# Layer 0's feed-forward of a two-layer trunk: a third slot for split weights, helpers one unit further ahead, and the sum of a modulation group three steps after its products

## The diff under test

A third slot (the place of `x_hi` and `x_lo`) joins the ring for `up0` and the first eight `down0` units; ScalarE's and VectorE's split work goes one unit further ahead while it is in use. `vada_total` comes three steps after the step in which VectorE finishes a group's products (before: one step), with the transposes one step behind it. In the list of loads, `in1` 0 and 1 move behind all of `down0`, and `in1` 5 behind ten of its units; `in1` 0 and 1 wait for the release of the third slot's last user.

```diff
-    add("down0", 8, 11, 128)
-    for k, i in enumerate((5, 0, 1)):
-        add("in1", 1, DT, 256, i)
-        add("down0", 2, 11, 128, 8 + 2 * k)
-    add("down0", 2, 11, 128, 14)
+    add("down0", 10, 11, 128)
+    add("in1", 1, DT, 256, 5)
+    add("down0", 6, 11, 128, 10)
+    add("in1", 2, DT, 256)
...
-        total_at_up = {f + 1: n // 4 for f, n in VADA_AT_UP.items() if n % 4 == 3}
-        total_at_down = {m + 1: n // 4 for m, n in VADA_AT_DOWN.items() if n % 4 == 3}
-        columns_at_up = {f + 1: q for f, q in total_at_up.items()}
-        columns_at_down = {m + 1: q for m, q in total_at_down.items()}
+        vada_end = {n // 4: f for f, n in VADA_AT_UP.items() if n % 4 == 3}
+        vada_end |= {n // 4: FT + m for m, n in VADA_AT_DOWN.items() if n % 4 == 3}
+        total_at = {f + min(3, FT + DT - 3 - f): q for q, f in vada_end.items()}
+        columns_at = {f + 1: q for f, q in total_at.items()}
...
-        ring_place = {s: n % SPLIT for n, s in enumerate(ring_units)}
-        former = {s: ring_units[n - SPLIT] for n, s in enumerate(ring_units) if n >= SPLIT}
+        third = lambda name, i: name == "up0" or (name == "down0" and i < 8)
+        ring_place, former = {}, {}
+        last_in = {place: None for place in range(SPLIT)}
+        last_in[SPLIT] = split_index[number[("up0", 0)]]
+        for s in ring_units:
+            places = range(SPLIT + 1 if third(*units[split_units[s]][:2]) else SPLIT)
+            ring_place[s] = min(places, key=lambda p: -1 if last_in[p] is None else last_in[p])
+            if last_in[ring_place[s]] is not None:
+                former[s] = last_in[ring_place[s]]
+            last_in[ring_place[s]] = s
+        x_user = split_units[last_in[SPLIT]]
...
-                        sp.wait_ge(*release[number[("up0", 0)]])
+                        sp.wait_ge(*release[number[("up0", 0)] if u == early[0] else x_user])
...
-                    ahead(f"up{l}", f)
+                    ahead(f"up{l}", f, SPLIT + 1)
...
-                    split_to(min(split_index[number[(f"down{l}", 2 * m + 1)]] + SPLIT, len(split_units)))
+                    ahead(f"down{l}", 2 * m + 1, SPLIT + third("down0", 2 * m + 3))
...
-                        low_share(*(("up0", f + 1) if f < FT - 1 else ("down0", 0)))
+                        low_until(*(("up0", f + 2) if f < FT - 2 else ("down0", f + 2 - FT)))
...
-                    for i in (2 * m + 1, 2 * m + 2):
-                        if i < 2 * DT:
-                            low_share("down0", i)
+                    low_until("down0", min(2 * m + 2 + third("down0", 2 * m + 3), 2 * DT - 1))
```

More of the change, by code:

```diff
@@ L516, in build @@
         jobs = [(kind, j) for kind in ("swa", "mla") for j in range(4)]
-        total_at_up = {f + 1: n // 4 for f, n in VADA_AT_UP.items() if n % 4 == 3}
-        total_at_down = {m + 1: n // 4 for m, n in VADA_AT_DOWN.items() if n % 4 == 3}
-        columns_at_up = {f + 1: q for f, q in total_at_up.items()}
-        columns_at_down = {m + 1: q for m, q in total_at_down.items()}
-        assert max(columns_at_up) < FT and max(columns_at_down) < DT
-        ring_units = [s for s, u in enumerate(split_units) if units[u][:2] not in SEAM_UNITS]
@@ L526, in build @@
-        ring_place = {s: n % SPLIT for n, s in enumerate(ring_units)}
-        former = {s: ring_units[n - SPLIT] for n, s in enumerate(ring_units) if n >= SPLIT}
+        vada_end = {n // 4: f for f, n in VADA_AT_UP.items() if n % 4 == 3}
+        vada_end |= {n // 4: FT + m for m, n in VADA_AT_DOWN.items() if n % 4 == 3}
+        total_at = {f + min(3, FT + DT - 3 - f): q for q, f in vada_end.items()}
+        columns_at = {f + 1: q for f, q in total_at.items()}
+        (total_at_up, total_at_down), (columns_at_up, columns_at_down) = (
+            ({f: q for f, q in at.items() if f < FT}, {f - FT: q for f, q in at.items() if f >= FT})
+            for at in (total_at, columns_at))
@@ new lines, in build @@
+        assert max(columns_at) < FT + DT
+        ring_units = [s for s, u in enumerate(split_units) if units[u][:2] not in SEAM_UNITS]
+        third = lambda name, i: name == "up0" or (name == "down0" and i < 8)
[8 more added lines that the diff above has]
+            last_in[ring_place[s]] = s
@@ L529, in high @@
+        x_user = split_units[last_in[SPLIT]]
         def high(s):
-            return w_hi[ring_place[s]] if s in ring_place else kr_hi if split_units[s] == number[("in1", 4)] else x_hi
+            return (*w_hi, x_hi)[ring_place[s]] if s in ring_place else kr_hi if split_units[s] == number[("in1", 4)] else x_hi
         def low_part(s):
-            return w_lo[ring_place[s]] if s in ring_place else kr_lo if split_units[s] == number[("in1", 4)] else x_lo
+            return (*w_lo, x_lo)[ring_place[s]] if s in ring_place else kr_lo if split_units[s] == number[("in1", 4)] else x_lo
@@ L1330, in split_to, with ahead @@
                     split_at[0] += 1
-            def ahead(name, i, last=None):
-                s = split_index[number[(name, i)]]
-                split_to(min(s + SPLIT, last if last is not None else s + SPLIT))
+            def ahead(name, i, depth=SPLIT):
+                split_to(split_index[number[(name, i)]] + depth)
             def evacuate(ring, key, dst, src, func=ACT.Copy, **kw):
@@ L1922, in vada, with low_until @@
                     ins.then_inc(S["vada_used"], 1)
+                due = [("up0", i) for i in range(2, FT)] + [("down0", i) for i in range(2 * DT)]
+                def low_until(name, i):
+                    while due and number[due[0]] <= number[(name, i)]:
+                        low_share(*due.pop(0))
                 for f in range(FT):
                     if f:
-                        low_share(*(("up0", f + 1) if f < FT - 1 else ("down0", 0)))
+                        low_until(*(("up0", f + 2) if f < FT - 2 else ("down0", f + 2 - FT)))
                     dense.was_read(dve, ("gate", l, f))
```

## The program it belongs to

```python
def adaln(cond, w, b):
    m = jax.nn.silu(cond) @ w + b          # w: 1024 x 6144 for each layer
    ...
    return jnp.split(m, 6, axis=-1)

def swiglu(h, w1, w3, w2):
    return (jax.nn.silu(h @ w1) * (h @ w3)) @ w2
...
        x = x + g1 * out
        h = rms_norm(x, norm2_g[l]) * (1.0 + sc2) + sh2
        x = x + g2 * swiglu(h, ffn_w1[l], ffn_w3[l], ffn_w2[l])
```

## The kernel as it stood

| What | Value |
|---|---|
| median of 3 runs | 681.35 us (680.86 to 689.81) |
| profiled execution: time, span of its slowest core | 682.14 us, 680.3 us |
| spans of the 8 cores | 669.6 to 680.3 us |
| TensorE busy, mean granted clock of the slowest core | 571.4 us (84%), 0.954 |
| VectorE, ScalarE, GpSimd busy | 412.6 us (61%), 229.2 us (34%), 257.9 us (38%) |
| read from HBM | 161.70 MB, 240 GB/s over the span |
| landing of a 1 MB modulation block that ScalarE asked for | 9.6 us (median) |
| up steps, by the first and last uf (L1931) | 281.7 to 434.4 us |

### Profiler output for the unedited kernel

How to read it: one execution, slowest core, us unless ns; L and a number is a source line. 1 busy time by engine, 2 the same in 40 slices (tenths; PEclk the granted TensorE clock), 3 DMA queues, 4 the chain that set the end, 5 groups by cost and what they waited for, 6 DMA issues and landing times. The chain is left out here.

```text
span 680.3 us, 11007 instructions; the slowest of 8 cores (669.6 to 680.3 us)
## 1 busy us (share of the span) xinstructions
PE 571.4 (84%) x4432; PEld 471.4 (69%) x4432; DVE 412.6 (61%) x703; ACT 229.2 (34%) x381; POOL 257.9 (38%) x188
## 2 busy tenths in 40 slices
PE   1559999699998897987989698988979999899562
PEld 0228888599886696986978698888978763565220
DVE  0556889999726868587888887578439353200001
ACT  0027324332456642533333334332454443210100
POOL 0002848668864238243335435456673110000000
PEclk9968999799999999999889989998998999899997
DMA  7999787368469599999979976598873599999990
GB/s 214 306 279 289 236 265 233 101 213 263 151 158 308 164 296 284 233 264 280 269 196 290 283 253 189 140 280 257 234 214 131 134 330 310 300 314 309 324 330 20
DMA packets 136704, 164.02 MB, mean 241 GB/s; under 512 B 6151, under 2 KB 105294, under 8 KB 136398
## 3 DMA queue, kind: packets, MB, share of 16 engines
q1 hardware_dynamic: 125552, 136.78, 67.8%
q10 hardware_dynamic: 11102, 26.54, 12.5%
HBM read 161.70 MB, written 1.61 MB: 240 GB/s over the span
## 5 line engine op out<-in xcount | busy, mean ns | idle before, releaser
L553 POOL TENSOR_TENSOR w<-raw,w 128x512 fp32r<-128x512 f32 x167 | 243.5, 1483 | 285.6 <-ACT w L1328 285.5
L566 PE MATMUL banks<-h_hi,w 128*128 128x256 f32 (+1 forms) x600 | 178.8, 298 | 21.3 <-POOL w L553 8.1
L567 PE MATMUL banks<-h_lo,w 128*128 128x256 f32 (+1 forms) x600 | 173.2, 289 | 0.0
L568 PE MATMUL banks<-h_hi,w 128*128 128x256 f32 (+1 forms) x600 | 173.1, 289 | 0.0
L566 PEld LDWEIGHTS banks<-h_hi,w 128*128 128x128 f32 (+1 forms) x600 | 117.9, 197 | 32.3 <-issue 16.0
L1328 ACT ACTIVATE w<-raw 128x2048 fp32r<-128x2048 f32 (+2 forms) x66 | 111.0, 1681 | 71.1 <-PE banks L568 59.7
L567 PEld LDWEIGHTS banks<-h_lo,w 128*128 128x128 f32 (+1 forms) x600 | 118.1, 197 | 0.2
L568 PEld LDWEIGHTS banks<-h_hi,w 128*128 128x128 f32 (+1 forms) x600 | 117.8, 196 | 0.2
L553 DVE TENSOR_TENSOR w<-raw,w 128x512 fp32r<-128x512 f32 (+1 forms) x66 | 60.4, 950 | 16.9 <-ACT w L1328 16.3
L566 PE MATMUL banks<-u_hi,w 128*128 128x256 f32 x176 | 50.8, 289 | 5.0 <-DVE w L553 5.0
L691 PE MATMUL banks<-raw,cond 128*32 128x256 f32 x448 | 35.7, 446 | 22.5 <-DMA raw<-in_ada_w 22.5
(11 more groups left out here) (388 smaller groups left out, 935.5 us busy)
## 6 DMA issues: line engine op xcount, KB each, us to landing
raw<-in_ada_w SPq DMA_DIRECT2D x28, 1024.0 KB, 9.7
raw<-in_ffn_w SPq DMA_DIRECT2D x44, 512.0 KB, 9.2
vada_raw<-in_ada_w ACTq DMA_DIRECT2D x20, 1024.0 KB, 9.6
raw<-in_w_in_even SPq DMA_DIRECT2D x18, 1024.0 KB, 10.0
raw<-in_ffn_w SPq DMA_DIRECT2D x12, 1024.0 KB, 18.6
raw<-in_ffn_w SPq DMA_DIRECT2D x16, 704.0 KB, 9.4
late<-in_ffn_w SPq DMA_DIRECT2D x9, 1024.0 KB, 18.7
part<-in_ffn_w SPq DMA_DIRECT2D x8, 1024.0 KB, 19.7
```

The lines of the kernel that those rows point to most:

```text
L553: eng.tensor_tensor(low_part(s)[:, at:to], buffers[buffer_of[u]][:, at:to], high(s)[:, at:to].bitcast(F32), ALU.subtract).then_inc(S[done], 1)
L566: pe.matmul(out, s_hi, m_hi, start=first and j == 0, stop=False)
L567: pe.matmul(out, s_hi, m_lo, start=False, stop=False)
L568: mm = pe.matmul(out, s_lo, m_hi, start=False, stop=last and j == len(terms) - 1)
```

## Forecast, written ahead of the run

It took VectorE, nearly as full as TensorE and with unchanged work and fetches, to limit the gain in layer 0's feed-forward: 681.35 us less 8 (up part) and 4 (down part) gives about 669 us, range 659 to 679.

## Measured

Change in run time: +0.54%.

The changed kernel takes 683.09 us (median of 20 runs, 681.06 to 701.55) beside 679.93 us of the kernel before (20 runs): a ratio of 1.0054, with a 95% interval of 1.0035 to 1.0073. It is a little slower, not 12 us faster.

A forecast was written before the change was run, and what follows sets the result against it.

The forecast's parts named there:

- That VectorE's loop bounds the up part, and that its fetches do not change: Layer 0's up part: VectorE's work and block fetches stay the same, so TensorE would in part wait for uf instead.
- 8 us for the up part: Layer 0's up part: of 11.5 us in which VectorE waited for TensorE's side, 8 us would be gained.
- 7.2 us for high parts: Up part: VectorE's wait for high parts, which wait for a free slot; 7.2 us of the 11.5 us.
- 4.3 us for finished banks: Up part: VectorE's wait for finished accumulator banks; 4.3 us of the 11.5 us.
- 4 us in the down part: Layer 0's down part: 4 of the 5.0 us in which TensorE waited for VectorE's low parts would go.
- That nothing is lost elsewhere: After the feed-forward: later transfers start when this part ends, so most of the 12 us should reach the end.
- late in-projection blocks: Attention's projection: two blocks queued behind down0 hold it by two transfers of 9.6 us, giving 688 us; no separate chance given.

## Afterwards

### Why the prediction was wrong

It forecast 669 us, 12 less than before, in three terms: VectorE would get back most of the 11.5 us in which it waited for TensorE's side in the up part (8 us), the down part would lose most of a 5.0 us wait of TensorE (4 us), and nothing would be lost elsewhere. Measured were 683.09 beside 679.93 us, 1.0054 (1.0035 to 1.0073).

**The main cause.** Layer 0's up part is set by VectorE's work and by its waits for the modulation blocks: 120 us of work and 16.2 us of such waits in the kernel before (medians of 8 cores). ScalarE asks for a block after uf (the product of gate and up) of one step, the block lands some 8 to 10 us later, VectorE makes its four passes, the low parts and the next uf, and only two blocks fit. TensorE's waits there were a consequence. The change removed those for hq (the sum of a modulation group) and for low parts, and the up part stayed at 150.1 us beside 149.7 us (median of 8 cores): TensorE waited 12.1 us before its transposes instead, since the copy that they need comes at the end of VectorE's turn (one step of this loop). The lower clock of TensorE does not explain this alone: with the feed-forward's input written as zeros the changed kernel's up part was 154.3 us beside 150.6 us, and with half of VectorE's passes left out 146.5 us beside 143.9 us, at clocks of 0.92 and 0.94 in it. With blocks asked for two steps ahead, a third place for them and one weight load moved behind the down part, the up part of the changed kernel fell from 147.8 to 132.5 us and its time from about 674 to 658 us on one chip. VectorE's waits for blocks went from 13.4 us to none, and its work there stayed at 122 us. The same edit in the kernel before gave 134.0 us and 0.9765 (0.9723 to 0.9807) of its time, and TensorE's waits for hq and VectorE's low parts vanished there without any third slot.

**That VectorE's loop bounds the up part, and that its fetches do not change:** right, and the prediction said that TensorE would in part only wait elsewhere. It expected this wait at the accumulator banks, for uf; that was 2.9 us, and the transposes were the larger place. It looked at one row of VectorE's waits for blocks, 8.2 us; all rows of that core together are 19.3 us, and this was the wait worth removing.

**The step that failed: 8 us for the up part.** It took VectorE's 7.2 us for high parts to be a wait for a free slot, which the third slot would remove. The trace of the kernel before shows no such wait. ScalarE copies a unit to its high part right behind u_hi, the high half of uf: on all 8 cores each of the 160 such copies in the up part starts within 0.2 us of the end of a u_hi, so none stood idle for a slot. And u_hi waits for VectorE's own uf. In a step without a block VectorE comes to its low parts soon after uf, and waits there for that copy. Core 4 of the kernel before (start, us, engine, line, output and input; in brackets the idle time before and what ended it):

```profile
354.73 0.41 DVE L1931 TENSOR_TENSOR uf<-sa,banks 128x256 f32<-128x256 f32 x1
...
355.17 0.42 ACT L1389 ACTIVATE u_hi<-uf 128x256 fp32r<-128x256 f32 x1 [4.30 <-DVE uf L1931]
...
355.72 1.92 ACT L1328 ACTIVATE w<-raw 128x2048 fp32r<-128x2048 f32 x1
...
357.67 2.40 DVE L553 TENSOR_TENSOR w<-raw,w 128x512 fp32r<-128x512 f32 x2 [1.86 <-ACT w L1328]
```

In the changed kernel ScalarE's copy and VectorE's low parts both moved one unit ahead, so the copy that VectorE needs still starts only behind the same uf: the wait was 8.2 us after, 7.2 us before (medians of 8 cores). The 4.3 us for finished banks lay at the two ends of the part; they are not a wait of each turn. So of the 8 us nothing came: the up part was 0.4 us longer in the measured profiles, and 1 us shorter where the blocks were in time.

**4 us in the down part:** the mechanism was right, the size was too large. In the kernels with zeros, and again in those with the earlier fetch, TensorE's wait for VectorE's low parts in the down part was 4.7 us without the change and 2.3 us with it (medians), about 2.4 us less and not 4. The down part itself went from 70.6 to 67.9 us and from 72.0 to 67.9 us, but the changed kernel was also granted more clock in it, 0.99 beside 0.98 and 0.95. In the measured profile it rose to 71.8 us, since TensorE was granted 0.84 there instead of 0.98.

**That nothing is lost elsewhere:** wrong by the clock, for which the prediction had no term. In the measured executions of the changed kernel the mean clock was 0.88 to 0.92, where the profile of the kernel before has 0.95, and already the part ahead of the change took 282.1 instead of 280.6 us. In later measurements, on two chips, the changed kernel had 0.94 to 0.95 and took 672.63 to 674.83 us in three executions, beside 676.21 to 677.93 us in three of the kernel before. So at like clocks the change looks worth about half a per cent (three executions of each, too few for an interval), and the half per cent that it lost goes with the clock. Why the clock was lower in the first measurement, or whether the change provoked this, is open: the clock of the part ahead of the change, whose code is the same, was lower as well (0.90 to 0.92 in its first 280 us, beside 0.93 to 0.98).

**The rival that it named,** late in-projection blocks: did not come about. What follows the feed-forward took 174.2 us beside 174.7 us.

### What to carry to other kernels

Before removing the waits of the busiest engine, follow the loop that paces the stage once around, from a wait back to the same wait one turn on: here uf, fetch, landing, passes, low parts, uf. If the engine's waits are not on that loop, they will only move; a fetch that takes longer than a step has to be asked for more than one step ahead, and that was worth 2.3% where three changes to the weight pipeline left the time half a per cent higher. A deeper ring helps only where its writer stands idle for a slot: look at the writer's own waits first. Here it had none in the up part (0.0 us), and what looked like a wait for a slot was the order of ScalarE's instructions.

### What the runs showed of the hardware

The granted clock was 0.81 on all four cores of one die from 435 to 470 us of the changed kernel, with TensorE busy without a pause; that lies between its two levels of 1.2 and 2.4 GHz, and successive matmuls of 256 columns were 133 ns apart beside 118 ns at 1.00 (medians). The Trainium skill, "TensorE: Matmul & The Clock Gate", in its Part 1 on the clock gate, describes a peak-current limiter that takes a whole die to 13/16 of 2.4 GHz, which is 0.81, under dense matmuls on its cores. The profile of the changed kernel agrees on that die; on the other, TensorE was as busy on three of the four cores, and the four were granted 0.85 to 0.87. But in a later measurement the same kernel, with the same data, was granted 1.00 in the same stretch (435 to 470 us, core 0, TensorE busy for 35.00 of 35.00 us), and with half of VectorE's passes left out all 8 cores had 1.00 over a down part of 64.5 us without a pause of TensorE. So here the measurement decides: whether that clock is taken away differs from chip to chip or from time to time.

VectorE's passes over a block took 0.75 us or 1.76 us, and its low parts 0.68 us or 1.77 us, for the same 128x512 elements (medians of those under and of those over 1 us in the up part of the kernel before). There, on 8 cores, 264 of the 269 over 1 us began while an instruction of GpSimd was under way, and 2 of the 507 under 1 us. No run took GpSimd's work away, so that it is the cause is not shown.
